# The context half of a retention layer moved in pieces between the experts' products

## The diff under test

The context's retention (features, q, k, scores, v, g, the product with the values, normalization, gating and the output product, four heads) is cut into 79 pieces. They are put at 96 points, six in each of the last 16 turns of the expert stage. GpSimd loads the weights for them in 64 halves of units (0.5 MiB each) into three places; keys and values of the context are written to DRAM and read back in the retention stage, which then works on 256 rows. The expert panels have two places instead of three, and the turns are written out instead of looped on TensorE, ScalarE and VectorE.

```diff
-        wide = [(halves(yacc...), halves(hid)),
-                (halves(gate_row, ...), halves(hT)), (halves(ring[:, 0]), halves(ring[:, 1]))]
+                (halves(gate_row, cst[:, tail:tail + 2048]), halves(hT))]
...
+            for h in range(c_units):                       # GpSimd
+                n, half = context_unit(h)
+                if h >= 3:
+                    pool.wait_ge(cx_used, h - 2)
+                pool.dma_start(context_raw(h), a["units_b"][n][:, half * HALF:half * HALF + HALF]).then_inc(cx_in[h % 3], 16)
...
+            def context(point):                            # TensorE
+                p = at_point[point]
...
+                if p.kind in ("q", "k"):
...
+                    for k in range(4):
+                        for u in range(2):
+                            for c, (x, y) in enumerate(three):
+                                m = pe.matmul(cbank[u][:, s], w[x][:, k, u * P:u * P + P], (cT_hi, cT_lo)[y][:, 4 * p.part + k, :], ...)
...
+                if p.kind in ("v", "g"):
+                    for t in range(XT):
+                        for k in range(2):
+                            for c, (x, y) in enumerate(three):
+                                m = pe.matmul(cbank[t][:, :], (cT_hi, cT_lo)[x][:, 2 * p.part + k, t * P:t * P + P], w[y][:, k, :], ...)
...
             def expert_pair(many=MANY, start=False, point=None):
+                beside = (lambda n: None) if point is None else (lambda n: context(point + n))
                 first_product(0, many)
...
+                beside(0)
                 first_product(1, many)
...
+                beside(1)
                 first_product(2, many)
                 turn_act(0)
+                beside(2)
                 first_product(3, many)
+                beside(3)
...
-            with turns(pe, TURNS, counts) as i:
-                expert_pair()
+            for i in range(TURNS):
+                expert_pair(point=POINTS * i)
...
             def queries_keys(i, half, n):                  # retention, TensorE
-                            m = pe.matmul(gemm.banks[j][:, :], w[x][:, k, j * P:j * P + P], columns_of[y][:, k, :],
+                            m = pe.matmul(gemm.banks[j][:, s], w[x][:, k, j * P:j * P + P], columns_of[y][:, k, 0:SEQ],
...
             def columns(i, which, half, n):
-                for t in range(4):
+                for t in range(XT):
...
             def mixed(i):
-                for t in range(4):
-                    src = [(n, n) for n in range(4)] if t < 2 else [(4, 2), (5, 3)]
+                for t in range(XT):
+                    for n in range(4):
...
+            def context(point):                            # VectorE
+                coming = at_point[point + 1] if point + 1 < len(at_point) else None
+                if coming and coming.unit is not None:
+                    h = coming.unit
+                    dve.wait_ge(cx_hi, h + 1)
+                    tt(context_lower(h), context_raw(h), chi[:, h % 2, :], ALU.subtract).then_inc(cx_lo, 1)
```

More of the change, by code:

```diff
@@ L62 @@
 ADA = 36
+HALF = UNIT // 2
+POINTS = 6
 LATE = 2
@@ L85, in first_units, with __init__, context_pieces, context_unit @@
     return r
+class Piece:
+    def __init__(self, kind, head, part, unit, fills, fulls):
+        self.kind, self.head, self.part, self.unit, self.fills, self.fulls = kind, head, part, unit, fills, fulls
+def context_pieces():
+    r, unit, fills, fulls = [], 0, 0, 0
+    work = [("feat", 0, 0), ("feat", 0, 1), ("gate", 0, 0)]
+    for i in range(RET_HEADS):
+        for kind, number in (("q", 2), ("k", 2), ("score", 1), ("v", 4), ("g", 4), ("mix", 1), ("rows", 1), ("out", 4)):
+            work += [(kind, i, part) for part in range(number)]
+    for kind, i, part in work:
+        weights = kind in ("q", "k", "v", "g", "out")
+        r.append(Piece(kind, i, part, unit if weights else None, fills, fulls))
+        closes = part == 3 if kind in ("v", "g") else part % 2 == 1 if weights else True
+        unit += weights
+        fills += 2 * closes
+        fulls += closes * (1 if weights else 2)
+    return r, unit, fills
+def context_unit(h):
+    i, at = divmod(h, 16)
+    n = at // 2
+    if n < 2:
+        first = 6 * (i > 0) + 8 * max(i - 1, 0)
+        return first + n, at % 2
+    if n < 6:
+        first = 2 if i == 0 else 10 + 8 * (i - 1)
+        return first + n - 2, at % 2
+    return (8 + 8 * i if i < RET_HEADS - 1 else 30) + n - 6, at % 2
+def context_points():
+    pieces, _, _ = context_pieces()
+    number = POINTS * TURNS
+    at = [None] * number
+    for n, p in enumerate(pieces):
+        at[n * (number - 1) // (len(pieces) - 1)] = p
+    return at
 class Count:
@@ L323, in program @@
             ring = raw.enter_context(nc.sbuf_tensor("ring", [P, 2, KT, 512], F32))
-        ring_lo = sb("ring_lo", 4, UNIT, dt=F32R)
+        with ExitStack() as raw:
+            cT_hi, cT_lo = [raw.enter_context(nc.sbuf_tensor(n, [P, KT, SEQ], F32R)) for n in ("cT_hi", "cT_lo")]
+            chi = raw.enter_context(nc.sbuf_tensor("chi", [P, 2, HALF], F32R))
+            craw = raw.enter_context(nc.sbuf_tensor("craw", [P, 2, HALF], F32))
+        with ExitStack() as raw:
+            raw.enter_context(nc.sbuf_tensor("below_l", [P, 2 * KT * SEQ + 2 * HALF], F32))
+            clo = raw.enter_context(nc.sbuf_tensor("clo", [P, 2, HALF], F32R))
+        ring_lo = sb("ring_lo", 4, UNIT, dt=F32R)
+        with ExitStack() as raw:
+            craw2 = raw.enter_context(nc.sbuf_tensor("craw2", [P, HALF], F32))
+            cv = raw.enter_context(nc.sbuf_tensor("cv", [P, XT, 512], F32))
+        clo2 = sb("clo2", HALF, dt=F32R)
+        crot_hi = sb("crot_hi", 4, SEQ, dt=F32R)
+        cg = sb("cg", XT, 512)
+        cq = sb("cq", 2, SEQ)
         tok = sb("tok", 4, D)
+        with ExitStack() as raw:
+            crot_lo = raw.enter_context(nc.sbuf_tensor("crot_lo", [P, 4, SEQ], F32R))
         xn = sb("xn", XT, D)
@@ L537, in program @@
         E = expert_sems("e_", len(wide))
+        cbank = bank[2:4]
+        cx_in = [sem(f"cx_in{n}") for n in range(3)]
+        cx_hi = sem("cx_hi")
+        cx_lo = sem("cx_lo")
+        cx_full = sem("cx_full")
+        cx_used = sem("cx_used")
+        cx_free = sem("cx_free")
+        cx_diag = sem("cx_diag")
+        cx_step = sem("cx_step")
+        cx_ask = sem("cx_ask")
+        cx_answer = sem("cx_answer")
+        cx_out = sem("cx_out")
+        cx_back = sem("cx_back")
+        at_point = context_points()
+        c_pieces, c_units, c_fills = context_pieces()
+        kept = [[p.fills + 2 for p in c_pieces if p.head == i and (p.kind, p.part) in (("k", 1), ("v", 3))]
+                for i in range(RET_HEADS)]
+        kv = nc.dram_tensor("kept_kv", (RET_HEADS, P, 2 * SEQ + XT * 512), F32, kind="Internal").ap()
         tiles_free = sem("tiles_free")
@@ L756, in _ @@
             first_panel(tiles_free, 2, 1, 1)
[L757 to L760, removed]
+            loads.n += 2
+            for j in range(2, 6):
                 panels_of_two((pe_[j], pe_[6 + j]), loads)
@@ L846, in _ @@
                     pool.dma_start(lnrow[:, j, :], param_row(a[name][n // 2, n % 2], D)).then_inc(rows_in, 16)
+                if n == 0:
+                    for i in range(RET_HEADS):
+                        context_back(i)
                 if n == 1:
@@ L976, in expert_pair @@
+            def expert_pair(first=None):
                 for c in range(2):
+                    if first is not None:
+                        for p in ((0,), (1, 2))[c]:
+                            context(first + p)
                     act.wait_ge(E["gemm"].free, evicted.at(2 * c + 1))
                     sigmoid_ready.send(act.activation(sig, act_h[:, c, :], ACT.Sigmoid, scale=1.702))
+                if first is not None:
+                    context(first + 3)
+                    context(first + 4)
@@ L979, in expert_pair @@
                 gathered_rows()
+                if first is not None:
+                    context(first + 5)
                 evicted.n += 6
@@ L983, in _ @@
             gathered_rows()
-            with turns(act, 1 + TURNS, counts) as i:
-                expert_pair()
+            expert_pair()
+            for i in range(TURNS):
+                expert_pair(POINTS * i)
             act.wait_ge(count_ready, 1)
@@ L1040, in _ @@
                 upper(n + 1)
-                root(4)
+                root(XT)
                 if more:
                     upper(n + 2)
-                for k in range(4):
+                for f in range(2):
                     b = turned.take()
-                    act.copy(rot_hi[:, k, :], b[:, :]).then_inc(rot_up, 1)
+                    act.copy(rot_hi[:, 2 * f:2 * f + 2, 0:SEQ], b[:, :].rearrange("p (k n) -> p k n", k=2)).then_inc(rot_up, 1)
                     turned.c.n += 1
@@ L1660, in _ @@
                 ada_turn(j, AD)
-            fillers = (EG, ES, EA, EM)
```

(150 more changed lines are left out.)

284 lines of the change are left out of this document (201 added, 83 removed).

## The program it belongs to

```python
def routed_moe(h, ...):            # 32 experts of 1024 -> 2 x 1024 -> 1024, four per row
    ...
x = x + gate2 * routed_moe(h, ...)
x = rms_norm(x, final_norm_w)
...
h = x * (1.0 + sc1) + sh1
hc = ctx * (1.0 + sc1c) + sh1c
q_c, k_c, v_c, g_c = project(h_ctx, w_ctx)          # retention_mixer, 4 heads of 256 / 512
s_f, o_cf = retention_chunk_scan(q_c, k_c, v_c, log_gamma[0], zeros, ctx_out)
s_b, o_cb = retention_chunk_scan(flip(q_c), flip(k_c), flip(v_c), log_gamma[1], zeros, ctx_out)
q_l, k_l, v_l, g_l = project(h_lat, w_in)
...                                                  # rotary embedding of q_l, k_l
_, o_lf = retention_chunk_scan(q_l, k_l, v_l, log_gamma[0], s_f, True)
_, o_lb = retention_chunk_scan(flip(q_l), flip(k_l), flip(v_l), log_gamma[1], s_b, True)
y_lat = finish(o_lf + flip(o_lb), g_l)               # layer norm, silu gate, @ w_o
y_ctx = finish(o_cf + flip(o_cb), g_c)
```

## Baseline

| what | value |
|---|---|
| median of three runs | 2615.64 us |
| profiled execution, its own time / its span | 2613.86 us / 2611.9 us |
| TensorE busy in the span | 2425.1 us (93%) |
| VectorE / ScalarE busy | 1218.1 us (47%) / 491.0 us (19%) |
| expert stage, moved by the DMA engines | 422 GB/s, busy share 1.00 |
| chain that ended last: TensorE / DMA / VectorE | 64% / 25% / 7% |
| TensorE busy from 1300 to 1700 us (retention) | 383.2 of 400 us |

### One profiled run, no edit

One profiled execution on the slowest core, in us unless ns is written; L12 is line 12 of the kernel. 1 busy time (PEld: TensorE's weight loads), 2 busy tenths in 40 slices (PEclk: granted clock), 3 DMA queues, 4 the chain that ended last, 5 costly groups with the idle time before them and its releaser, 6 DMA issues.

```text
span 2611.9 us, 41457 instructions
## 1 busy us (share of the span) xinstructions
PE 2425.1 (93%) x17092; PEld 1545.8 (59%) x17092; DVE 1218.1 (47%) x2432; ACT 491.0 (19%) x646; POOL 25.8 (1%) x46
## 2 busy tenths in 40 slices
PE   6998999999999999999799999989999999987998
PEld 5887643333332233323276877767888877765997
DVE  2446433222222223222454353538545566776876
ACT  1211110000000000000122313222222213332432
POOL 0000000000000000000000000000000000000000
PEclk8999999999999999999999999999999999998999
DMA  8788899999999999999721212212322223231652
GB/s 344 297 315 329 316 377 421 422 422 422 422 422 422 422 422 422 422 422 422 323 81 65 82 64 81 81 49 97 113 97 96 96 81 103 96 126 65 226 183 74
DMA packets 90616, 636.08 MB, mean 244 GB/s; under 512 B 10128, under 2 KB 10784, under 8 KB 15600
## 3 DMA queue, kind: packets, MB, share of 16 engines
q1 hardware_dynamic: 85904, 616.93, 59.7%
q0 software_dynamic: 4608, 17.66, 2.0%
HBM read 633.50 MB, written 1.05 MB: 243 GB/s over the span
## 4 chain that ended last, share of the span: by engine, by line
PE 64%; DMA 25%; DVE 7%; issue 2%; ACT 1%; SPq 1%; DVEq 0%; ACTq 0%
DMA hid<-in_panels_e 22%; PE bank L203 10%; PE bank L1844 10%; PE bank L1825 9%; PE bank L1712 6%; PE bank L1764 3%; PE bank L1698 3%; PE bank L1319 3%; PE bank L1176 2%; DMA ring<-in_units_a 2%; PE bank L1743 2%; PE bank L1921 1%; PE bank L1903 1%; PE bank L1248 1%; DVE scratch L3124 1%
## 5 line engine op out<-in xcount | busy, mean ns | idle before, releaser
L203 PE MATMUL bank<-hid,scratch 128*32 128x512 f32 x544 | 234.7, 607 | 0.0
L203 PE MATMUL bank<-hT,scratch 128*32 128x512 f32 x544 | 228.6, 594 | 0.0
L203 PE MATMUL bank<-ring,scratch 128*32 128x512 f32 x2048 | 226.4, 594 | 0.0
L203 PEld LDWEIGHTS bank<-ring,scratch 128*32 128x32 f32 x2048 | 63.0, 110 | 149.1 <-issue 146.4
L203 PE MATMUL bank<-diag_gtmp,scratch 128*32 128x512 f32 x752 | 116.1, 593 | 28.1 <-DMA hid<-in_panels_e 28.1
L2610 DVE TENSOR_SCALAR scratch<-bank 128x512 f32<-128x512 f32 x32 | 22.1, 692 | 250.6 <-PE bank L203 250.6
L978 ACT ACTIVATE scratch<-scratch 128x512 f32<-128x512 f32 x32 | 20.1, 630 | 625.3 <-DVE scratch L2606 625.3
L2993 DVE TENSOR_TENSOR w_lo<-ring,w_hi 128x2048 fp32r<-128x2048 f32 x46 | 105.4, 2291 | 67.5 <-ACT w_hi L1066 67.4
L203 PE MATMUL bank<-rows,scratch 128*32 128x512 f32 x752 | 116.2, 594 | 16.0 <-DMA hT<-in_panels_e 16.0
L2606 DVE TENSOR_SCALAR scratch<-bank 128x512 f32<-128x512 f32 x32 | 22.1, 692 | 224.3 <-PE bank L203 224.3
L1825 PE MATMUL bank<-hT_hi,w_hi 128*128 128x512 f32 (+1 forms) x352 | 126.0, 358 | 0.8 <-ACT mtmp L1077 0.8
(11 more groups left out here) (560 smaller groups left out, 4918.8 us busy)
## 6 DMA issues: line engine op xcount, KB each, us to landing
ring<-in_panels_e SPq DMA_DIRECT2D x128, 1024.0 KB, 23.2
ring<-in_units_a SPq DMA_DIRECT2D x88, 1024.0 KB, 7.2
hid<-in_panels_e SPq DMA_DIRECT2D x64, 1024.0 KB, 25.3
hT<-in_panels_e SPq DMA_DIRECT2D x64, 1024.0 KB, 23.7
ring<-in_panels_m SPq DMA_DIRECT2D x64, 1024.0 KB, 5.1
yacc<-in_panels_e SPq DMA_DIRECT2D x32, 1024.0 KB, 23.0
diag_gtmp<-in_panels_e SPq DMA_DIRECT2D x32, 1024.0 KB, 23.4
rows<-in_panels_e SPq DMA_DIRECT2D x32, 1024.0 KB, 21.8
```

What stands on the lines that cost most here:

```text
L203: m = self.pe.matmul(b[s:s + STRIP, :], lhs(k)[:, s:s + STRIP], v, start=(first and k == 0), stop=(k == KT - 1))
```

## On the chip

Change in run time: -1.2%.

The changed kernel takes 2582.5 us (median of four runs, 2581.6 to 2583.7) against 2614.9 us for the kernel before (median of four runs, one more than in the table above): the ratio is 0.9876, with a 95% interval of 0.9861 to 0.9892, so it is 32.4 us or 1.2% faster. The profiled execution took 2581.59 us, its span is 2579.9 us.

What follows compares the result with a forecast made beforehand. The prediction took expert panels (DMA share 1.00) to bound the expert stage and TensorE to bound retention and after; 2615.6 + 185 - 177 gave about 2623 us, predicted as 2622 us, range 2588 to 2658.

Steps and rivals of the forecast that it cites:

- strongest way to the other side: Whole kernel: TensorE absorbs all 55 us, retention keeps pace; 158 - 195, about 2580 us; faster overall had chance 0.37.
- What paces the kernel: Expert stage: panels set the pace, DMA share 1.00, TensorE busy 911 of 980 us; retention and after: TensorE.
- The work moved: Context work into the expert stage: 46 + 130 + 14 + about 23 = 213 us; retention loses about 207 us.
- q and k cost nothing extra at half the columns: q and k products: 512 columns take 226 ns, 256 about 120 ns, so halving the columns costs nothing.
- The room: Expert stage: TensorE's waits of about 55 us can hide at most 55 us of the moved work.
- The price added in the expert stage: Expert stage: 27 us for product changes, two panel places and 33.5 MB more weights; stage grows by about 185 us.
- the first two terms: Expert stage: 213 us of context work moved in, of which at most 55 us can be hidden.
- The price added in retention: Retention: about 1 us more waiting for most units, 20 to 30 us in all; retention saves about 177 us.
- the lost cover of the normalization: Start of retention: the context's first products had hidden the normalization of x, about 8 us.
- The sum: Whole kernel: 2615.6 + 185 for the expert stage - 177 for retention = about 2623 us.
- Both errors: Allowances for new waits: 27 us of costs in the expert stage, 20 to 30 us of waiting in retention.

## Afterwards

### Why the prediction missed

**Outcome.** The forecast was 2622 us, slower; measured were 2582.5 us, faster by 32.4 us and below the range of 2588 to 2658. It is near the 2580 us that the prediction gave as its strongest way to the other side, the case that TensorE absorbs all its waits for panels without new ones and retention keeps its pace. The terms there were 158 us more and 195 us less; 163.9 more and 195.9 less were measured. This case, and not the one forecast, is what happened.

**The main cause.** Before, TensorE waited 46.4 us for expert panels while the DMA engines were busy without a break. The context's products, which need nothing of the experts, now fill this time; the waits for panels are 3.5 us, and TensorE sets the pace of the stage. Three measurements show it. The kernel before, with the float32 bias product that opens each first product of the experts done twice (56 us more of products in that stage), took 4.4 us more, and its waits for panels fell to 1.8 us. The changed kernel without the context's 33.5 MB of loads took 2582.2 us, no less. With two thirds of the large context products left out (118 us) the changed kernel took 2527.8 us, 54.8 us less, the waits for panels then being back at 47.5 us.

**What paces the kernel: right.** The prediction read from a DMA share of 1.00 and from TensorE's idle time that panels pace the experts and TensorE the rest. The Trainium skill, in "Perfetto Trace Analysis", section "Optimization Strategy", says that where the most contended engine changes over time, interleaving the regimes may help; this case agrees, with 24.0 us less idle time of TensorE between the start of the experts and the start of the MLP.

**The work moved: right.** 213 us of TensorE work in the expert stage and 207 us less in retention were forecast; busy time rose by 199.2 us and fell by 205.7 us. The growth is a net one: it holds 6.5 us less of busy time for the same expert products. The claim that q and k cost nothing extra at half the columns holds nearly: 336 products of 512 columns took 79.6 us before, 0.237 us each; afterwards the same number with the 256 columns of x took 41.5 us, and 384 with those of the context 50.4 us, 0.124 and 0.131 us each.

**The room: right as a bound.** At most 55 us were to be hidden in the expert stage. The run with doubled bias products hid about 51 us; in the changed kernel the waits for panels fell by 42.9 us, and the idle time of the stage by 35.3 us. The Trainium skill, in "Perfetto Trace Analysis", section "Identifying the Most-Contended Engine", warns that busy time of matmuls misjudges how near TensorE is to its peak. For the free room it served here as an upper bound: 58.1 us idle, 44.5 us of them filled by the doubled bias products.

**The price added in the expert stage: wrong.** The step was "with changes between kinds of products, two panel places instead of three, and 33.5 MB more of weights I add 27 us", for a growth of 185 us. The stage grew by 163.9 us, where 213 less 55 is 158, so in the forecast's own terms 6 us are left for these costs. The trace gives nearly the same: 199.2 us more busy time, 42.9 us less waiting for panels and 7.6 us more waiting for other things; the first two terms were each forecast 12 to 14 us too large, and that cancels. The third place was worth 9.7 us in the kernel before, where TensorE waits for panels; with four bias products for one in the kernel before, where it does not wait for them, the kernel with two places took 2822.7 us and with three 2825.3 us. Leaving out the loads of 33.5 MB gained nothing (2582.2 against 2582.5 us). What did grow is the gather's wait for a VectorE copy, by 8 us. Whether changes between kinds of products cost anything was not tried. The error in method was to charge for pressure on the DMA engines in a stage whose limit the same change moves to TensorE.

**The price added in retention: wrong in size.** The step was that, with units of half the work, rounding (1.90 + 2.29 us in series, two places) would leave "about 1 us more waiting for most units, 20 to 30 us in all", and that the lost cover of the normalization costs about 8 us. TensorE's idle time grew by 12.9 us in all, and its waits for rounded weights were 4.2 us, in three waits. The forecast's own rows spoke against the term: 1.90 + 2.29 = 4.19 us in series is less than the 5.5 us for which it had a unit keep TensorE. The normalization stands as one wait of 13.9 us, but the stretch up to it is 3.4 us shorter than before, with 5.0 us more idle time in it. Retention and the normalization fell by 192.8 us, not by 177, and the start of the MLP by another 3.1 us.

**The sum.** Taken with the measured terms it is 163.9 - 192.8 - 3.1 = -32.0 us, where +185 - 177 = +8 was forecast. Of the 40 us between them 21 lie in the expert stage and 19 behind it. Both errors were allowances for new waits that no row had shown, and both stood on the same side.

### What to carry to other kernels

Where one stage waits for data and a later one for TensorE, and part of the later work depends on nothing in between, the gain of moving it in is bounded by the waits of the first stage for that data (46.4 us here, for 58.1 us idle): read them from the list of waits, and measure them by adding harmless work of the same engine. Price queue depth and additional loads by the engine that will be the limit after the change, not by the one before. And do not add allowances on one side for each thing that might go wrong: bound the new serial chain by the slack per unit, and put the doubt into the range.

### What the runs showed of the hardware

TensorE's clock can fall without any idle time. In the run with four float32 bias products in a row, each with 32 of the array's 128 rows in use, TensorE was busy 496.69 of 500 us, and yet its granted clock was 0.91 in the mean, with stretches at 0.50 (1.2 GHz) that begin near the end of 46 of the 64 such rows. With one or two of these products in a row, the mean clock from 800 us to the end of the stage was 1.00. The lower clock cost some 90 us, estimated from the mean clock of 0.91 for 0.99 over a stage of 1161 us. The Trainium skill, in "TensorE: Matmul & The Clock Gate", section "What's actually happening", has the clock follow how busy the engine has been; here the records show the engine busy without a gap where the clock fell. What it is about these products that lowers the clock was not tried.

The context's pieces have no such effect: between 800 and 1300 us of the changed kernel the granted clock is 1.00. The loads of 0.5 MiB that GpSimd issued beside the panel stream did not hold TensorE up either, as the run without them took as long. Such a load landed 8.1 us after its issue in the median,

```profile
craw<-in_units_b POOLq DMA_DIRECT2D x64, 512.0 KB, 8.1
```

while a step of the stage takes 11.6 us (1115.92 us over 16 turns of six steps) and the 64 loads are issued 16.5 us apart in the mean, from 368.6 to 1406.9 us.
